# Sample tile first through the mixer, its experts beside the prompt's mixer, the prompt's experts at the end

## The chip, the cores and the metric

One core of a Trainium2 chip. The metric is the device time of one execution in microseconds (us); lower is better.

## The reference

One layer of a network is applied to 256 tokens of a prompt and, separately, to 8 streams of 16 new tokens each (128 tokens, the "sample") that have a cache of 128 positions and a recurrent state. Everything is float32. Cut to what matters:

```python
mix, state = token_mixer(x, pos, past, w_in, ...)      # projections, sparse attention, conv + SSD branch, gates, w_out
h = layer_norm(DN_ALPHA * x + mix, ln1_g, ln1_b)
h = layer_norm(DN_ALPHA * h + peer(h, peer_wq, ...), ln2_g, ln2_b)

def peer(x, ...):                                      # 8 heads x 16 experts of 16384, per token
    q = (x @ wq); s1, s2 = q_halves @ keys1.T, keys2.T
    v1, i1 = top_k(s1, 16); v2, i2 = top_k(s2, 16)     # then top 16 of the 256 sums
    act = gelu(einsum('td,thkd->thk', x, u[expert]))
    return einsum('thk,thkd->td', gate * act, v[expert])
```

Both token sets use the same weights. The outputs are also the new keys, values, convolution rows and SSD states.

## The kernel before

The 384 tokens are three tiles of 128: tiles 0 and 1 are the prompt, tile 2 is the sample. `Pass PR` is the prompt's two tiles, `Pass ST` the sample's one.

**The mixer** (`mixer(q)`, a function of each engine's program) goes through phases: start (transposes of x), conv, dt, qkv, tails, rope, attention, ya, ssd, z, yT, ym, gates, mixedT, out, hT, wq, scores. A product phase takes weights in tiles of 1024 by 512 (2 MB; conv 1024 by 384, 1.5 MB) through two buffers `wbuf`, which SyncE refills as TensorE is done with each. One weight tile makes 16 matmul records a token tile (L792; L833 in conv, L1104 in out). In the prompt's mixer one of the two gates turns is made early, in the attention phase: `early_gates` (L878). In the sample's ssd phase SyncE brings 16 chunks of the old state through two buffers `sst` (L583) and stores the new ones (L579); a buffer is refilled when its store has landed.

**The experts.** A token tile has 128 expert columns (8 heads by 16). Per column, GpSimd gathers a row of u for each of the 128 tokens (L653, 512 KB) and a row of v (L658, 512 KB); VectorE makes the dot product with h (L1489, in the tail L2021); ScalarE the gelu and a diagonal matrix of the weights; TensorE multiplies the diagonal by the v rows in two matmuls of 512 columns (L726, L727: two records each), which add up in two PSUM banks.

A block is two columns (`WB`), with four slots for u and four for v. One **tick** takes VectorE and ScalarE on by a block, and TensorE by the block two before. Ticks are called at named places of a mixer by `steps.at(place)`, in the same order on each engine; `TICKS_AT` says how many at each place.

**The picks.** `pick(t, half, pause)` (VectorE, L1944 to L2004) finds the experts of four heads of a tile; `pause` is called at eight points in it. `idx_ready` lets GpSimd gather.

**The order before.** First `mixer(PR)` with no ticks. Then `mixer(ST)` with 115 ticks in it: its start and conv phases hold the four picks of the prompt with their ticks, and the later phases take the rest, so the experts of both prompt tiles (128 blocks) run beside the sample's mixer. Then `pick(2, 0)` and `pick(2, 1)` with the last ticks. Then the **tail**: the sample's 128 columns in 16 turns of eight columns (`PB`), with eight slots for u and eight for v, and `finish(2)`, the last layer norm.

GpSimd's gathers copy their indices to `islot` first, and wait on a semaphore against a register that counts up (L651 to L657).

## Time and profile before

| | us |
|---|---|
| median of 3 runs | 2185.1 |
| lowest, highest run | 2184.1, 2194.3 |
| span of the profiled execution | 2197.0 |

| engine | busy us | share |
|---|---|---|
| TensorE matmul | 1744.4 | 79% |
| VectorE | 1086.9 | 49% |
| ScalarE | 435.3 | 20% |
| GpSimd | 843.3 | 38% |
| DMA | 563.39 MB | mean 256 GB/s |

Busy shares are means over stages that have different limits: the prompt's mixer ends at 642 us, the sample's at about 1700 us, the first dot product of the tail is at 1816 us. The span is read from the first to the last instruction of the profiled execution; it is 11.9 us above the median of the runs.

### The profile page before, as it was taken

The numbers are of one execution on the slowest core, as the hardware profiler recorded it, in microseconds if no ns is written. First come the engines' busy times: TensorE is split into PE (matmuls) and PEld (weight loads), VectorE is DVE, ScalarE is ACT, GpSimd is POOL, SyncE is SP. The second block draws the span as 40 slices with busy tenths as digits, with TensorE's granted clock in tenths as the row PEclk, the third lists the DMA queues.
The fourth block names the chain that finished last, engine by engine and source line by source line (L and its number), as shares of the span: only waits on it lengthen the run. The fifth ranks groups of instructions, "written<-read, shape, count | busy, mean of one in ns | idle before, by whom it ended". The sixth has DMA issues, their size and how long they took to land.

```text
span 2197.0 us, 17908 instructions
## 1 busy us (share of the span) xinstructions
PE 1744.4 (79%) x5473; PEld 909.0 (41%) x5473; DVE 1086.9 (49%) x2606; ACT 435.3 (20%) x1031; POOL 843.3 (38%) x840
## 2 busy tenths in 40 slices
PE   7998888899888666787789778777989675766765
PEld 6844565444457222334445334333434222322322
DVE  3516456202147999535553645443142995343452
ACT  1211311201021111130332222114121122112111
POOL 0000000000003665554653554444143667777773
PEclk9999888999999988998889888889999988888888
DMA  6432011433359998996877897879898889999995
GB/s 203 168 137 105 8 70 54 178 134 115 133 171 339 351 315 285 335 375 226 276 267 276 298 314 253 274 264 372 288 388 288 311 311 345 368 361 353 364 363 224
DMA packets 220760, 563.39 MB, mean 256 GB/s; under 512 B 19770, under 2 KB 70394, under 8 KB 220250
## 3 DMA queue, kind: packets, MB, share of 16 engines
q0 software_dynamic: 112352, 408.88, 51.5%
q1 hardware_dynamic: 108050, 152.58, 20.3%
q10 hardware_dynamic: 288, 1.05, 0.1%
q8 instruction: 36, 0.59, 0.1%
q14 instruction: 34, 0.28, 0.0%
HBM read 550.23 MB, written 12.23 MB: 256 GB/s over the span
## 4 chain that ended last, share of the span: by engine, by line
PE 49%; DVE 19%; DMA 12%; issue 9%; POOL 5%; ACT 4%; another core or an unknown queue 1%; POOLq 0%; SPq 0%; DVEq 0%; ACTq 0%
PE bank L792 18%; PE bank L726 7%; PE bank L727 6%; PE bank L833 5%; DVE BIG L1489 4%; DMA wbuf<-in_w_in_dram 4%; ACT BIG L1164 3%; POOL BIG L658 3%; DMA out_s_ssm_dram<-BIG 3%; PE bank L772 2%; POOL BIG L653 2%; DMA BIG<-in_peer_v_dram,small 2%; PE bank L1104 2%; DMA BIG<-in_peer_u_dram,small 2%; DVE BIG L1947 2%
## 5 line engine op out<-in xcount | busy, mean ns | idle before, releaser
L726 PE MATMUL bank<-BIG 128*128 128x512 f32 x768 | 454.9, 677 | 267.5 <-DMA BIG<-in_peer_v_dram,small 117.6
L653 POOL DMA_INDIRECT BIG<-in_peer_u_dram,small x384 | 407.2, 1060 | 475.3 <-DVE small L1489 354.1
L658 POOL DMA_INDIRECT BIG<-in_peer_v_dram,small x384 | 409.1, 1065 | 194.6 <-issue 111.0
L792 PE MATMUL bank<-wbuf,BIG 128*128 128x512 f32 x992 | 435.1, 598 | 12.9 <-DMA wbuf<-in_w_in_dram 7.1
L727 PE MATMUL bank<-BIG 128*128 128x512 f32 x768 | 431.1, 645 | 0.0
L726 PEld LDWEIGHTS bank<-BIG 128*128 128x128 f32 x768 | 156.1, 215 | 488.1 <-issue 424.6
L1489 DVE CUSTOM_DVE_ANT_0 BIG<-BIG 128x1024 f32<-128x1024 f32 x256 | 303.9, 1221 | 14.4 <-DMA BIG<-in_peer_u_dram,small 12.6
L792 PEld LDWEIGHTS bank<-wbuf,BIG 128*128 128x128 f32 x992 | 189.1, 192 | 253.9 <-issue 235.0
L727 PEld LDWEIGHTS bank<-BIG 128*128 128x128 f32 x768 | 162.3, 211 | 216.1 <-issue 216.1
L2021 DVE CUSTOM_DVE_ANT_0 BIG<-BIG 128x1024 f32<-128x1024 f32 x128 | 156.3, 1226 | 182.5 <-DMA BIG<-in_peer_u_dram,small 137.0
L1164 ACT ACTIVATE BIG<-cst,small 128x128 f32<-128x128 f32 x384 | 127.7, 392 | 470.2 <-DVE small L1484 345.1
L1164 ACT ACTIVATE BIG<-bank 128x512 f32<-128x512 f32 (+8 forms) x211 | 103.1, 510 | 491.3 <-PE bank L772 175.4
L772 PE MATMUL bank<-cst,BIG 128*128 128x128 f32 (+3 forms) x551 | 92.5, 323 | 104.4 <-DMA BIG<-in_state_ssm_dram 48.6
L833 PE MATMUL bank<-BIG,wbuf 128*128 128x256 f32 (+1 forms) x768 | 133.6, 338 | 17.6 <-DMA wbuf<-in_w_in_dram 12.7
L833 PEld LDWEIGHTS bank<-BIG,wbuf 128*128 128x128 f32 x768 | 121.7, 200 | 30.0 <-DMA wbuf<-in_w_in_dram 11.9
L772 PEld LDWEIGHTS bank<-cst,BIG 128*128 128x128 f32 (+3 forms) x551 | 72.4, 162 | 140.3 <-DMA BIG<-in_state_ssm_dram 55.2
L1164 ACT ACT_TABLE_LOAD x85 | 109.1, 1283 | 50.3 <-PE bank L833 31.5
L1164 ACT ACTIVATE small<-small 128x2 f32<-128x2 f32 (+3 forms) x152 | 31.0, 205 | 431.4 <-DVE small L2021 137.0
L666 POOL COPY small<-BIG 128x8 uint32 (+1 forms) x32 | 11.4, 358 | 228.5 <-DVEq L1994 228.5
L1812 DVE SCALAR_TENSOR_TENSOR BIG<-BIG,small,bank 128x128 f32<-128x128 f32 x128 | 36.0, 343 | 94.6 <-PE bank L1051 92.8
L625 POOL DMA_DIRECT2D out_p_ssm_dram<-BIG x1 | 1.2, 1173 | 199.0 <-ACT BIG L1164 199.0
L1164 ACT ACTIVATE BIG<-BIG 128x1024 f32<-128x1024 f32 (+2 forms) x42 | 30.4, 754 | 202.7 <-DVEq L1903 136.0
(186 smaller groups left out, 1274.8 us busy)
## 6 DMA issues: line engine op xcount, KB each, us to landing
wbuf<-in_w_in_dram SPq DMA_DIRECT2D x24, 2048.0 KB
wbuf<-in_w_in_dram SPq DMA_DIRECT2D x16, 1536.0 KB
wbuf<-in_w_ssm_br_dram SPq DMA_DIRECT2D x8, 2048.0 KB
wbuf<-in_peer_wq_dram SPq DMA_DIRECT2D x8, 2048.0 KB
wbuf<-in_w_attn_br_dram SPq DMA_DIRECT2D x4, 2048.0 KB
wbuf<-in_w_out_dram SPq DMA_DIRECT2D x4, 2048.0 KB
BIG<-in_state_ssm_dram SPq DMA_DIRECT2D x16, 512.0 KB, 6.1
out_s_ssm_dram<-BIG SPq DMA_DIRECT2D x16, 512.0 KB
```

The lines of the kernel that those rows point to most:

```text
L653: pool.indirect_dma_start(slot, None, table_u, bass.IndirectOffsetOnAxis(ap=idx, axis=0)).then_inc(u_in[j], 16)
L658: pool.indirect_dma_start(slot, None, table_v, bass.IndirectOffsetOnAxis(ap=idx, axis=0)).then_inc(v_in[j], 16)
L726: mm(acc[0][:, :], dg[:, j, :], slots[j][:, 0:512], start=False, stop=False, skip_group_check=True)
L727: mm(acc[1][:, :], dg[:, j, :], slots[j][:, 512:1024], start=False, stop=False, skip_group_check=True).then_inc(used, 1)
L772: return nc.tensor.transpose(dst, src, ids)
L792: last = mm(dst[:, :], lhs(b, k, toks[t]), wbuf[b][:, k, :], start=(k == 0), stop=(k == KC - 1))
L833: last = mm(dst[:, 0:q.tok], wbuf[b][:, k, j * P:(j + 1) * P], q.xT[:, k, :], start=(k == 0), stop=(k == KC - 1))
L1104: last = mm(dst[:, :], q.xT[:, k, toks[t]], wbuf[b][:, k, :], start=(k == 0), stop=(k == KC - 1))
L1164: return nc.scalar.activation(o, i, func, **kw)
L1489: nc.vector.tensor_tensor_reduce(uslot[slot], uslot[slot], htile(k // BLOCKS), 1.0, 0.0, ALU.mult, ALU.add, dots[k % 2][:, j:j + 1]).then_ ...
L1947: own(nc.vector.max_index(idx[:, at], val[:, at], s))
L2021: nc.vector.tensor_tensor_reduce(uslot8[j], uslot8[j], hS, 1.0, 0.0, ALU.mult, ALU.add, dots8[:, j:j + 1]).then_inc(dot8_done, 1)
```

## The change

`mixer(ST)` now runs first and has no ticks. Then `mixer(PR)` runs with 57 ticks at its places: `pick(2, 0)` and `pick(2, 1)` are at its start, so the ticks are those of the sample's 64 blocks. `pick(0, 0)` with eight ticks follows. The tail has 32 turns of eight columns, for both prompt tiles; `pick(0, 1)` and `finish(2)` stand ahead of it, `pick(1, 0)` and `pick(1, 1)` after its 4th and 8th turn, `finish(0)` after the 18th, none with ticks. `early_gates` is gone: the gates phase makes both turns. Small loads and the prompt's stores move from GpSimd's queue to SyncE's. GpSimd's gathers are written out, take their indices from `eidx` and wait for constants. Loops of the mixers are written out.

```diff
-PROMPT_BLOCKS = 2 * BLOCKS
-TICKS = PROMPT_BLOCKS + 3
+TICKS = BLOCKS + 2
 PB = 8
+TURNS = P // PB
 PICK_STEPS = 8
-
-TICKS_AT = dict(pick=1, conv=1, dt=1, qkv=1, tails=2, rope=1, keys=2, item1=2, item2=1, item3=1, ya=1,
-                select=1, xbt=2, seg=1, state=1, group=1, y=1, z=1, yT=1, ym=0, gates=1, mixedT=1, out=1, hT=1, wq=1,
-                scores=2)
+ORDER = {2: 0, 0: 1, 1: 2}
+
+TICKS_AT = dict(pick=(1,), conv=(1,), dt=(0,), qkv=(1, 0, 1, 1), tails=(0,), rope=(1,), keys=(1,), select=(1,),
+                item1=(0,), item2=(1, 0), item3=(0,), ya=(1,), xbt=(0,), seg=(0,), y=(1,), z=(1,), yT=(1,), ym=(1,),
+                gates=(1,), mixedT=(1,), out=(0, 1), hT=(1,), wq=(1, 0), scores=(0,))
 
 
...
-        PR, ST = Pass(0, (0, 1)), Pass(1, (2,))
...
+        ST, PR = Pass(0, (2,)), Pass(1, (0, 1))
...
-            for q in (PR, ST):
-                if q.streams:
-
+            for q in (ST, PR):
...
             table_u, table_v = a["peer_u"][0], a["peer_v"][0]
 
-
-            want_u, want_v = pool.alloc_register("want_dots"), pool.alloc_register("want_used")
-            pool.reg_mov(want_u, 1)
-            pool.reg_mov(want_v, 1)
-            pool.sem_inc(dot_done, SLOTS)
-            pool.sem_inc(v_used, SLOTS)
-
-            def gather_u(slot, j, idx, done=dot_done):
-                pool.wait_ge(done, want_u)
-                pool.reg_add(want_u, want_u, 1)
-                pool.indirect_dma_start(slot, None, table_u, bass.IndirectOffsetOnAxis(ap=idx, axis=0)).then_inc(u_in[j], 16)
-
-            def gather_v(slot, j, idx, used=v_used):
-                pool.wait_ge(used, want_v)
-                pool.reg_add(want_v, want_v, 1)
-                pool.indirect_dma_start(slot, None, table_v, bass.IndirectOffsetOnAxis(ap=idx, axis=0)).then_inc(v_in[j], 16)
-
-            def v_rows(g, b):
-                for j in range(WB):
-                    gather_v(vslot[b % 2 * WB + j], b % 2 * WB + j, islot[g][:, b * WB + j:b * WB + j + 1])
-
-            def rows(g, at, with_v):
-
-                own(pool.tensor_copy(islot[g], eidx[:, at:at + 4 * WB] if isinstance(at, int) else eidx[:, ds(at, 4 * WB)]))
-                own.settle()
-                for b in range(4):
-                    for j in range(WB):
-                        gather_u(uslot[b % 2 * WB + j], b % 2 * WB + j, islot[g][:, b * WB + j:b * WB + j + 1])
-                    if with_v or b >= 2:
-                        v_rows(g if b >= 2 else 1 - g, (b - 2) % 4)
+            def gather(table, slot, col, done):
+                pool.indirect_dma_start(slot, None, table, bass.IndirectOffsetOnAxis(ap=eidx[:, col:col + 1], axis=0)).then_inc(done, 16)
+
 
             pool.wait_ge(idx_ready, 1)
-            for g in range(2):
-                rows(g, g * 4 * WB, g > 0)
-            turn_rows = 2 * 4 * WB
-            half_turns = P // 2 // turn_rows
-            for n in range(4):
-                first, times = (turn_rows, half_turns - 1) if n == 0 else (n * P // 2, half_turns)
-                pool.wait_ge(idx_ready, n + 1)
-                with loop(pool, times, (own.step, 2)) as i:
-                    for g in range(2):
-                        rows(g, i * turn_rows + (first + g * 4 * WB), True)
-            for b in (2, 3):
-                v_rows(1, b)
-
-            pool.wait_ge(idx_ready, 5)
-
-            pool.sem_inc(dot8_done, 2 * P + PB)
-            pool.sem_inc(v8_used, 2 * P + PB)
-
-            def rows8(b, at, slots):
-                if slots[0] == 0:
-                    own(pool.tensor_copy(islot8[b], eidx[:, at:at + PB] if isinstance(at, int) else eidx[:, ds(at, PB)]))
-                    own.settle()
+            for b in range(BLOCKS + 2):
+                if b == BLOCKS // 2:
+                    pool.wait_ge(idx_ready, 2)
+                if b < BLOCKS:
+                    for j in range(b % 2 * WB, b % 2 * WB + WB):
+                        if b >= 2:
+                            pool.wait_ge(dot_done, WB * (b - 2) + j % WB + 1)
+                        gather(table_u, uslot[j], 2 * P + b * WB + j % WB, u_in[j])
+                c = b - 2
+                if c >= 0:
+                    for j in range(c % 2 * WB, c % 2 * WB + WB):
+                        if c >= 2:
+                            pool.wait_ge(v_used, WB * (c - 2) + j % WB + 1)
+                        gather(table_v, vslot[j], 2 * P + c * WB + j % WB, v_in[j])
+
+
+            pool.wait_ge(idx_ready, 3)
+            pool.wait_ge(sb_filled, before[2, "end"][1])
+
+            def rows8(n, slots):
                 for j in slots:
-                    gather_u(uslot8[j], slot_sem[j], islot8[b][:, j:j + 1], dot8_done)
+                    if n:
+                        pool.wait_ge(dot8_done, PB * (n - 1) + j + 1)
+                    gather(table_u, uslot8[j], n * PB + j, u_in[slot_sem[j]])
                 for j in slots:
-                    gather_v(vslot8[j], slot_sem[j], islot8[b][:, j:j + 1], v8_used)
-
-            rows8(0, 2 * P, range(PB - SLOTS))
-
-            pool.wait_ge(dot_done, SLOTS + 2 * P)
-            pool.wait_ge(v_used, SLOTS + 2 * P)
-            rows8(0, 2 * P, range(PB - SLOTS, PB))
-            rows8(1, 2 * P + PB, range(PB))
-            half_turns = P // PB // 4
-            for first, times in ((2 * P + 2 * PB, half_turns - 1), (2 * P + P // 2, half_turns)):
-                with loop(pool, times, (own.step, 2)) as i:
-                    for b in range(2):
-                        rows8(b, i * (2 * PB) + (first + b * PB), range(PB))
-                pool.wait_ge(idx_ready, 6)
+                    if n:
+                        pool.wait_ge(v8_used, PB * (n - 1) + j + 1)
+                    gather(table_v, vslot8[j], n * PB + j, v_in[slot_sem[j]])
+
+            rows8(0, range(PB - SLOTS))
+
+            pool.wait_ge(dot_done, P)
+            pool.wait_ge(v_used, P)
+            rows8(0, range(PB - SLOTS, PB))
+            for n in range(1, 2 * TURNS):
+                if n % (TURNS // 2) == 0:
...
             def tick(k):
 
                 b = k - 2
-                if b in (0, BLOCKS):
-                    open_sums(b // BLOCKS)
-                if 0 <= b < PROMPT_BLOCKS:
+                if b == 0:
+                    open_sums(2)
+                if b >= 0:
                     pe.wait_ge(diag_ready, b + 1)
                     for j in range(b % 2 * WB, b % 2 * WB + WB):
-                        expert_rows(diag, v_used, j, vslot, (v_in[j], 16 * (b // 2 + 1)))
-                if b in (BLOCKS - 1, PROMPT_BLOCKS - 1):
-                    close_sums()
+                        expert_rows(2, diag, v_used, j, vslot, (v_in[j], 16 * (b // 2 + 1)))
+                if b == BLOCKS - 1:
+                    close_sums(2)
 
...
+                    if not q.first and half >= 4:
                         step("pick")
...
+                if q.first:
+                    time_steps()
+                    phase("qkv")
+                    products("qkv", 2, x_part, vf, vbank)
+                else:
+                    for _ in range(2):
+                        step("pick")
+                    time_steps()
+                    for _ in range(2):
+                        step("pick")
+                    phase("qkv")
+                    product("qkv", 0, x_part, vf, vbank)
+                    for _ in range(4):
+                        step("conv")
+                    product("qkv", 1, x_part, vf, vbank)
+                    for _ in range(4):
+                        step("conv")
+                    step("dt")
+                    for _ in range(2):
+                        step("qkv")
+                    products("qkv", 1, x_part, vf, vbank)
 
 
...
-                phase("early")
-                if not q.streams:
-                    early_gates(0)
...
-                products("gates", 2 if q.streams else 1, x_part, vf, vd, vbank)
+                phase("ym")
+                products("ym", 2, lambda b, k, tok: q.yTv[:, 8 * b + k, tok], vf, vbank)
...
             own(nc.vector.memset(zero, 0.0))
+            mixer(ST)
             mixer(PR)
-            mixer(ST)
+            pick(0, 0, lambda place: steps.at("pick"))
             places.append(list(steps.seen))
-            for half in range(2):
-                pick(2, half, lambda place: steps.at("pick"))
             steps.run(TICKS)
-
-            landed = [Count(u_in[s], start=2 * P // SLOTS if s < SLOTS else 0, step=16) for s in slot_sem]
-            gelu_c, w_c = Count(gelu_done, start=PROMPT_BLOCKS), Count(w_ready, start=PROMPT_BLOCKS)
-            with loop(dve, P // PB, (gelu_c, 1), (w_c, 1), *((c, 1) for c in landed)) as i:
-                for j in range(PB):
-                    landed[j].take(dve)
-                    nc.vector.tensor_tensor_reduce(uslot8[j], uslot8[j], hS, 1.0, 0.0, ALU.mult, ALU.add,
-                                                   dots8[:, j:j + 1]).then_inc(dot8_done, 1)
-                gelu_c.take(dve)
-                w_c.give(tt(w88, gl8, gate[:, ds(i * PB + 2 * P, PB)], ALU.mult))
+            pick(0, 1, lambda place: None)
             finish(2)
+
+            landed = [Count(u_in[s], start=P // SLOTS if s < SLOTS else 0, step=16) for s in slot_sem]
+            gelu_c, w_c = Count(gelu_done, start=BLOCKS), Count(w_ready, start=BLOCKS)
+
+            def blocks(t, first, times):
+                with loop(dve, times, (gelu_c, 1), (w_c, 1), *((c, 1) for c in landed)) as i:
+                    for j in range(PB):
+                        landed[j].take(dve)
+                        nc.vector.tensor_tensor_reduce(uslot8[j], uslot8[j], htile(t), 1.0, 0.0, ALU.mult, ALU.add,
+                                                       dots8[:, j:j + 1]).then_inc(dot8_done, 1)
+                    gelu_c.take(dve)
+                    w_c.give(tt(w88, gl8, gate[:, ds(i * PB + (t * P + first * PB), PB)], ALU.mult))
+
+            blocks(0, 0, 4)
+            pick(1, 0, lambda place: None)
+            blocks(0, 4, 4)
+            pick(1, 1, lambda place: None)
+            blocks(0, 8, TURNS - 8)
+            blocks(1, 0, 2)
+            finish(0)
+            blocks(1, 2, TURNS - 2)
+            finish(1)
...
```

## Rows read from the trace of the kernel before

**Rows 1.** Windows of the prompt's mixer: stretch, length, busy us of PE, PEld, DVE, ACT, POOL, granted clock, DMA share, GB/s.
```profile
16.50:160.00 143.50, 143.47 (x545) 102.26 (x546) 52.48 (x118) 23.75 (x41) 0.00 (x0) 0.99 0.46 159
160.00:256.40 96.40, 78.76 (x369) 49.04 (x367) 58.43 (x155) 30.75 (x99) 3.80 (x7) 0.91 0.21 72
...
285.50:370.00 84.50, 64.75 (x362) 50.76 (x360) 62.08 (x124) 16.32 (x23) 0.00 (x0) 0.83 0.07 26
370.00:642.00 272.00, 249.91 (x676) 120.21 (x676) 55.22 (x109) 41.71 (x85) 5.61 (x9) 0.96 0.40 141
```

**Rows 2.** Windows of the sample's mixer with the prompt's ticks, and of the tail.
```profile
712.00:900.00 188.00, 127.32 (x233) 49.90 (x232) 174.14 (x519) 34.23 (x96) 120.81 (x118) 0.87 0.91 320
950.00:1187.00 237.00, 191.16 (x775) 103.83 (x774) 115.60 (x236) 61.77 (x161) 128.42 (x124) 0.90 0.78 279
1187.00:1480.00 293.00, 223.35 (x728) 114.59 (x727) 153.15 (x352) 65.75 (x146) 136.88 (x128) 0.85 0.83 278
1480.00:1700.00 220.00, 196.59 (x485) 88.80 (x484) 65.76 (x127) 56.10 (x110) 74.34 (x76) 0.97 0.92 337
1828.60:2168.30 339.70, 233.90 (x481) 99.24 (x481) 148.15 (x253) 59.12 (x151) 243.32 (x247) 0.86 0.96 359
```

**Rows 3.** Timeline of PE in the sample's z phase: start, us, line, count.
```profile
1480.65 7.03 PE L792 MATMUL bank<-wbuf,BIG 128*128 128x512 f32 x16
1487.51 1.02 PE L726 MATMUL bank<-BIG 128*128 128x512 f32 x2
...
1490.95 7.03 PE L792 MATMUL bank<-wbuf,BIG 128*128 128x512 f32 x16
```

**Rows 4.** Timeline of PE at the sample's conv, two turns and the next.
```profile
644.01 10.98 PE L833 MATMUL bank<-BIG,wbuf 128*128 128x128 f32 x96 [1.02 <-DVE BIG L1503]
659.27 12.38 PE L833 MATMUL bank<-BIG,wbuf 128*128 128x128 f32 x96 [4.28 <-DMA wbuf<-in_w_in_dram]
```

**Rows 5.** Windows about one weight load of the prompt's mixer, issued at 412.45.
```profile
402.00:404.00 2.00, 2.00 (x6) 0.91 (x5) 0.00 (x0) 0.00 (x0) 0.00 (x0) 1.00 1.05 410
412.40:420.00 7.60, 7.60 (x20) 3.30 (x19) 1.44 (x4) 1.19 (x2) 0.00 (x0) 1.00 0.81 276
420.00:424.00 4.00, 4.00 (x11) 1.85 (x10) 1.34 (x3) 0.00 (x0) 0.00 (x0) 1.00 0.00 0
```

**Rows 6.** Timeline of SP, PE and DVE at two chunks of state.
```profile
1247.51 0.37 SPq L583 DMA_DIRECT2D BIG<-in_state_ssm_dram  x1
1247.92 0.58 SPq L579 DMA_DIRECT2D out_s_ssm_dram<-BIG  x1
...
1251.77 1.10 PE L772 MATMUL bank<-cst,BIG 128*128 128x128 f32 x8 [2.14 <-DMA BIG<-in_state_ssm_dram]
...
1253.11 0.37 SPq L583 DMA_DIRECT2D BIG<-in_state_ssm_dram  x1
...
1257.53 0.38 SPq L579 DMA_DIRECT2D out_s_ssm_dram<-BIG  x1
```

**Rows 7.** Timeline of PE in the prompt's attention: the two early gates.
```profile
163.44 13.90 PE L878 MATMUL bank<-wbuf,BIG 128*128 128x512 f32 x32
...
192.84 14.86 PE L878 MATMUL bank<-wbuf,BIG 128*128 128x512 f32 x32
```

**Rows 8.** Timeline of DVE: first instruction of `pick(2, 0)`, and of `pick(2, 1)`.
```profile
1708.46 0.48 DVE L1944 MAX8 BIG<-BIG 128x8 f32<-128x128 f32 x2
...
1764.46 0.49 DVE L1944 MAX8 BIG<-BIG 128x8 f32<-128x128 f32 x2
```

**Rows 9.** Page, groups of instructions: a tick's dot product on DVE.
```profile
L1489 DVE CUSTOM_DVE_ANT_0 BIG<-BIG 128x1024 f32<-128x1024 f32 x256 | 303.9, 1221 | 14.4 <-DMA BIG<-in_peer_u_dram,small 12.6
```

**Rows 10.** Timeline of the tail: first dot product, first and last turn on PE, output.
```profile
1816.13 1.23 DVE L2021 CUSTOM_DVE_ANT_0 BIG<-BIG 128x1024 f32<-128x1024 f32 x1 [0.26 <-issue]
...
1828.64 2.07 PE L726 MATMUL bank<-BIG 128*128 128x512 f32 x2 [16.90 <-ACT BIG L1164]
...
2168.27 2.07 PE L726 MATMUL bank<-BIG 128*128 128x512 f32 x2 [9.00 <-ACT BIG L1164]
...
2193.95 0.36 SPq L606 DMA_DIRECT2D out_y_sample_dram<-BIG  x1
```

**Rows 11.** Timeline of POOL in the tail: two gathers and the copy of indices.
```profile
2006.48 0.94 POOL L658 DMA_INDIRECT BIG<-in_peer_v_dram,small  x1 [0.30 <-issue]
2007.72 0.94 POOL L658 DMA_INDIRECT BIG<-in_peer_v_dram,small  x1 [0.30 <-issue]
2008.67 0.20 POOL L695 COPY small<-BIG 128x8 uint32 x1
2009.65 0.96 POOL L653 DMA_INDIRECT BIG<-in_peer_u_dram,small  x1 [0.79 <-POOL small L695]
```

More of the change, by code:

```diff
@@ L128, in at @@
     def at(self, place):
+        share = TICKS_AT[place]
+        self.run(share[self.seen.count(place) % len(share)])
         self.seen.append(place)
-        self.run(TICKS_AT[place])
 class Count:
@@ L534, in whole @@
                     pass
-            for q in (PR, ST):
-                if q.streams:
+            for q in (ST, PR):
+                if not q.first:
                     load_x(sp, q, q.x1, x_in)
@@ L854, in mixer @@
-                step("dt")
+                for half in range(8):
+                    b = half % 2
+                    loaded[b].take(pe)
+                    for j in range(3):
+                        dst = sbank()
+                        for k in range(KC):
+                            last = mm(dst[:, 0:q.tok], wbuf[b][:, k, j * P:(j + 1) * P], q.xT[:, k, :],
+                                      start=(k == 0), stop=(k == KC - 1))
+                        sf.give(last)
+                    if not q.first and half >= 4:
+                        step("pick")
@@ L856, in x_part, with time_steps @@
                 def x_part(b, k, tok):
                     return q.xT[:, k, tok]
-                products("qkv", 2, x_part, vf, vd, vbank)
+                def time_steps():
+                    phase("dt")
+                    pe.wait_ge(wdt_in, 16)
+                    pe.wait_ge(const_in, 32)
+                    for t in q.tiles:
+                        dst = sbank()
+                        for k in range(KC):
+                            last = mm(dst[:, 0:SH], q.xT[:, k, toks[t]], wdt[:, k, :], start=(k == 0), stop=(k == KC - 1))
+                        sf.give(last)
@@ L980, in mixer @@
                         turn_q(nt, O_QI if nv == KVH else nv * REP * HD)
-                    if m == 1 and not q.streams:
-                        early_gates(1)
-                        assert vf.n == before[0, "attention"][0] + EARLY
                     step("item2")
@@ L1113, in mixer @@
                 step("hT")
-                products("wq", 2, x_part, sf, sd, sbank)
+                phase("wq")
+                products("wq", 2, x_part, sf, sbank)
                 phase("keysT")
-                if not q.streams:
+                if q.first:
                     pe.wait_ge(keys_in, 32)
@@ L1494, in mixer @@
             def mixer(q):
-                step = steps.at if q.streams else (lambda place: None)
+                step = (lambda place: None) if q.first else steps.at
                 L = {t: q.tiles.index(t) for t in q.tiles}
@@ L1601, in mixer @@
                 step("dt")
-                for i in turns(dve, q.streams, 2, (vf, 2 * nt), (vd, 2 * nt)):
+                for i in range(2):
                     for b in range(2):
@@ L1870, in mixer @@
                 step("yT")
-                for i in turns(dve, q.streams, 2, (vf, 2 * nt), (vd, 2 * nt)):
+                for i in range(2):
                     for b in range(2):
```

574 lines of the change are left out of this document (258 added, 316 removed).

## The prediction

> **What bounds the kernel now.** I read the two sets of windows first, then the timeline of TensorE (PE) and SyncE (SP), the timeline of VectorE (DVE), and the tail. Three stages have three limits. The prompt's mixer, alone, is PE's: from the first conv matmul at 16.5 us to 642, PE idles 59 us, and the DMA engines are 7 to 46% busy [rows 1]. The sample's mixer with the prompt's ticks (642 to 1700) is near two limits at once: PE 68 to 89% busy, DMA 78 to 92% [rows 2]. The tail is DMA's: 96% busy, while PE waits 106 of 340 us [rows 2]. One turn of the tail takes (2168.27 - 1828.64)/15 = 22.65 us [rows 10]; it moves 16 gathers of 0.524 MB, 8.39 MB, so 370 GB/s, where PE needs 8 x 1.715 = 13.7 us (below). So an expert column costs 2.83 us in the tail, and only 1.715 us of PE where other work has time for its gathers. The reader should ask of the change which columns move from a place where they are cheap to one where they are dear.
>
> **The change, as a sum.** Before, 256 columns were mixed in and 128 stood in the tail; after, 128 and 256. And before, it was the large mixer that ran alone; after, it is the small one. I build the new span from four parts.
>
> *A. Sample mixer alone, with no ticks.* A product of one token tile takes PE 6.86 us (1480.65 to 1487.51) and a tick 3.43 us (1487.51 to the next product at 1490.95, less its rounding) [rows 3]. A weight load issued at 412.4 has landed by 420, 7.6 us [rows 5], longer than the 6.86 us that PE spends on the other buffer: (6.86 + 7.6)/2 = 7.2 to 7.4 us a product when nothing else covers it.
> - Start to the first conv matmul: 15 us (16.5 before, with twice the x to load) [rows 1].
> - Conv: eight turns of 5.5 us (10.98 for two), with 4.3 us of waiting where the cache's loads stood in the queue ahead [rows 4]; the constant table and the caches now both stand there. 55.
> - dt and qkv: 2 + 4 x 7.3 = 31.
> - tails, rope, attention, ya: 237 us before with 29 ticks [rows 2]; less 29 x 3.43 = 99 this is 138. PE idled 46 of the 237 us, and of the waits some were for gathers that are gone; I take off a little over half of the 46: 112.
> - ssd: a chunk's chain is load 4.3 (1247.5 to 1251.8), work 5.8 (1251.8 to the store at 1257.5), store to next load 5.2 (1247.9 to 1253.1), 15.2 us for a buffer, two buffers: 7.6 a chunk [rows 6]. Per group two chunks are prefetched; 27 us for four, 13 for the rest of the group; four groups and 10 to 15 ahead: 170. From the other side: 293 less 30 ticks is 190 [rows 2].
> - z to wq: 220 before with 17 ticks, less 58 = 162 [rows 2]; the waits that ticks covered come back, about 10: 172 with scores.
>
> A = 15 + 55 + 31 + 112 + 170 + 172 = 555 us. Bounds: 515 (attention and ssd with shorter waits) and 600 (138 for attention, 190 for ssd).
>
> *B. Prompt mixer with 57 ticks.* Alone 625.5 us from first conv matmul to end [rows 1]. Ahead of it PE waits for x to be copied, behind two of the pick's pieces: +10. `early_gates` filled holes in the attention phase with 13.9 and 14.9 us of matmuls [rows 7]; its time there stays (rope and the selection are DVE's) and 28 us come back in the gates phase. The ticks: the first two have no matmuls, 55 x 3.43 = 189; three of them fall into the holes that the gates left, -10; pick(0, 0) may start ahead of the second tile's scores, -7. The picks themselves lie beside conv: DVE needs some 90 us for two picks with eight ticks, 49 for conv and 21 for its ticks, and PE by then has 176 us of work. B = 625.5 + 10 + 28 + 189 - 10 - 7 = 835. Bounds: 790 (ticks go into the 59 us in which PE idles [rows 1]) and 860 (each tick's two dot products, 2 x 1.22 us [rows 9], lengthen DVE's part in attention and ssd, where DVE is 61 and 73% busy [rows 1]).
>
> *C. Between.* pick(0, 0) with eight ticks: 1764.46 - 1708.46 = 56 us [rows 8]. pick(0, 1) has no ticks: 56 less eight of 2.6 us and 2 of waiting, 33. finish(2): 7. C = 96. Only the gathers for 16 slots lie beside it.
>
> *D. Tail.* From first dot product to first turn on PE 12.5, 31 turns of 22.65 = 702, and from the last turn's start to the end of the span 2197.0 - 2168.3 = 28.7 [rows 10]: 743. The picks of tile 1 now stand in it with no ticks, 33 us each. When DVE leaves, eight v gathers of this turn, then eight u and eight v of the next may still be issued: 24 x 1.42 = 34 us of DMA work. So each costs about 2 us; if that cover is gone, 33. D = 747. Queued behind DVE in a pick are u gathers on GpSimd, which wait for slots, and behind those the v gathers, and PE.
>
> The written-out gathers drop the copy of indices (1 us a turn) [rows 11] and perhaps the 0.3 us between gathers. GpSimd needs 16 x 1.25 + 1 = 21 us a turn, less than 22.65, and DMA hides it: nothing is gained, unless GpSimd paces the turn. Loops written out: PE's products ran with no gap in the loops (143.47 busy of 143.5) [rows 1], so nothing there. Small loads moved to SP's queue add 1 or 2 us each in front of weights that are prefetched: nothing.
>
> Sum: 555 + 835 + 96 + 747 = 2233 us of span, against 2197.0 before: +36. The span stood 11.9 us above the median of the runs, so I predict **2221 us**, 1.6% slower.
>
> **Rivals.**
> - *Ticks vanish in the prompt mixer's idle time.* PE idles 59 us there [rows 1], 37 of it in attention and ssd. For it: a tick can start when PE waits. Against: the places of ticks are fixed in the program, and DVE's share of the tick stands in its own chain. It would take 45 off B: 2176, no change that can be told.
> - *GpSimd, not DMA, paces the tail* (ends on the other side). For it: 21 of 22.65 us are GpSimd's own issue time, and weight loads have moved 410 GB/s [rows 5, 11]. With constants a turn would take 8.39/0.410 = 20.5 us, 2.15 less, over 32 turns -69: 2152, faster. Against: 96% DMA share at 359 GB/s [rows 2]. It decides from 1.5 us a turn (48 us in all) on. The Trainium skill (DMA: Bandwidth & Descriptors, Where 436 GB/s comes from) names a fabric ceiling of about 435 GB/s and says that between HBM and SBUF a limit of about 358 binds; by the first a turn would be 19.3 us, by the second 23.4. The trace, at 370 in the tail, is near the second, but its 410 for a weight load is above it.
> - *The picks in the tail are not hidden*: 2 x 33 - 4 = +62, 2283. For it: u slots are only eight. Against: the count of 24 gathers above.
> - *The sample mixer alone is slower still*: short bursts with waits leave PE at the lower of its clocks (granted 0.83 in the prompt's ssd [rows 1]), and each load's wait is seen. A = 600: 2266.
>
> **How the numbers follow.** Differences within 0.5% (10.9 us) of 2185.1 are about what a measurement of this kernel can't tell from no change. Forecast 0.55, own range 2190 to 2250; ticks vanish 0.18; GpSimd paces 0.08; picks not hidden 0.08; slower mixer 0.11. The range 2172 to 2283 leaves out GpSimd's case and the far ends of the others. Slower than 2196: most of the forecast (0.53), picks and mixer (0.19), a little of the first rival: 0.74. Within: 0.15. Faster: 0.11, GpSimd's case and the lower end of the first.
>
> **What would show it.** The prompt's first conv matmul near 565 us; the end of its mixer near 1390; the first dot product of the tail near 1485; turns of 22.6 us to the end, with two gaps under 5 us after the 4th and the 8th. A turn under 21.5 us, a sample mixer under 515 us, or a tick that adds under 2.7 us to the prompt's mixer would make me wrong to the fast side; DMA idle for 30 us at each pick of the tail to the slow side.

## The result, and the profile after

The changed kernel takes 2221.6 us at the median of four runs (2213.1 to 2232.2), against 2184.6 in the kernel before beside it: a ratio of 1.0191, with a 95% interval of 1.013 to 1.025. It is slower. The forecast was 2221 us. That the figures meet is partly luck. Of the parts, B was too low and A, C and D too high, and D itself holds two errors of opposite sign. The span came out 16 us below the forecast; but the profiled execution stood 4.7 us below the median, where the forecast took 11.9 us above it, as before, and these 16.6 us cancel the 16.

| term | forecast | measured | where it is read |
|---|---|---|---|
| A, sample mixer alone | 555 | 543.7 | first instruction of `pick(2, 0)` |
| B, prompt mixer with ticks | 835 | 867.9 | 1411.61 - 543.70 |
| C, between | 96 | 91.6 | 1503.16 - 1411.61 |
| D, tail | 747 | 713.7 | 2216.9 - 1503.16 |
| span | 2233 | 2216.9 | |

The timelines of VectorE (DVE) and TensorE (PE) in the kernel after give the marks of the table: the first instruction of `pick(2, 0)`, the same of `pick(0, 0)`, the first dot product of the tail, and the first and last turn on PE. The kernel before has such marks in [rows 8] and [rows 10].

```profile
543.70 0.49 DVE L1868 MAX8 BIG<-BIG 128x8 f32<-128x128 f32 x2
1411.61 0.49 DVE L1868 MAX8 BIG<-BIG 128x8 f32<-128x128 f32 x2
1503.16 1.22 DVE L1951 CUSTOM_DVE_ANT_0 BIG<-BIG 128x1024 f32<-128x1024 f32 x1
1515.66 2.07 PE L656 MATMUL bank<-BIG 128*128 128x512 f32 x2 [47.43 <-ACT BIG L1101]
2189.41 1.12 PE L656 MATMUL bank<-BIG 128*128 128x512 f32 x2 [4.29 <-ACT BIG L1101]
```

Windows of the kernel after, with the columns of [rows 1]: the prompt mixer's start, conv, dt and qkv; attention; ya; ssd; z to scores; the stage between; the tail.

```profile
543.70:775.30 231.60, 209.30 (x695) 129.85 (x693) 161.02 (x463) 34.83 (x92) 86.17 (x77) 0.97 0.73 261
775.30:900.50 125.20, 93.11 (x377) 54.90 (x375) 77.27 (x195) 57.16 (x143) 43.69 (x40) 0.82 0.54 185
900.50:936.50 36.00, 35.97 (x81) 15.96 (x82) 7.48 (x14) 3.04 (x7) 5.56 (x5) 0.96 0.37 133
936.50:1056.00 119.50, 95.17 (x426) 63.17 (x424) 80.94 (x163) 43.94 (x65) 38.26 (x35) 0.86 0.46 156
1056.00:1411.61 355.61, 336.86 (x848) 155.54 (x848) 94.89 (x173) 74.96 (x152) 89.92 (x78) 0.97 0.63 227
1411.61:1503.16 91.55, 44.50 (x121) 20.18 (x120) 84.67 (x292) 15.67 (x37) 41.82 (x40) 0.80 0.64 229
1503.16:2216.90 713.74, 511.77 (x1036) 215.86 (x1036) 393.00 (x809) 124.49 (x322) 504.10 (x496) 0.85 0.94 367
```

The tail holds the surprise. ScalarE (ACT) makes one gelu a turn, so its timeline in the kernel after counts the turns, here around the first pick in the tail:

```profile
1571.30 0.21 ACT L1101 ACTIVATE small<-small 128x8 f32<-128x8 f32 x1 [17.40 <-DVE small L1951]
1614.39 0.21 ACT L1101 ACTIVATE small<-small 128x8 f32<-128x8 f32 x1 [8.97 <-DVE small L1951]
1628.80 0.21 ACT L1101 ACTIVATE small<-small 128x8 f32<-128x8 f32 x1 [10.02 <-DVE small L1951]
1652.93 0.21 ACT L1101 ACTIVATE small<-small 128x8 f32<-128x8 f32 x1 [16.16 <-DVE small L1951]
1673.41 0.21 ACT L1101 ACTIVATE small<-small 128x8 f32<-128x8 f32 x1 [16.10 <-DVE small L1951]
```

A steady turn is 20.48 us (1652.93 to 1673.41), and stays so to within 0.1 us for most of the tail; before it was 22.65 on the mean [rows 10], and uneven: between its gelus, from the third turn on, 21.4 to 25.4 us. The execution that was profiled before stood 11.9 us above the median, so a usual turn there was somewhat shorter. The window of the kernel after over nearly 14 turns, the second below, has 410 GB/s, where the tail before had 359 [rows 2]. The first window is the pick's last 11 us.

```profile
1595.00:1606.00 11.00, 0.00 (x0) 0.00 (x0) 9.88 (x21) 1.54 (x2) 0.00 (x0) 0.50 0.42 168
1860.00:2140.00 280.00, 224.10 (x447) 94.51 (x446) 141.44 (x238) 51.47 (x131) 213.51 (x219) 0.85 1.03 410
```

From 1571.30 to 1652.93 are three turns and the pick: 81.6 us, where three turns are 61.4. The pick cost 20.2 us; the second, by the same reckoning, 18.8. The forecast gave them 2 each. The timeline of GpSimd (POOL) in the kernel after, from the last gather that it could still issue, says why:

```profile
1593.70 0.94 POOL L602 DMA_INDIRECT BIG<-in_peer_v_dram,BIG  x1 [0.30 <-issue]
1606.60 1.68 POOL L602 DMA_INDIRECT BIG<-in_peer_u_dram,BIG  x1 [11.97 <-DVE small L1951]
1608.59 1.99 POOL L602 DMA_INDIRECT BIG<-in_peer_u_dram,BIG  x1 [0.30 <-issue]
1610.88 1.99 POOL L602 DMA_INDIRECT BIG<-in_peer_u_dram,BIG  x1 [0.30 <-issue]
1613.17 1.99 POOL L602 DMA_INDIRECT BIG<-in_peer_u_dram,BIG  x1 [0.30 <-issue]
```

GpSimd waited 12 us for VectorE to free a u slot. Then its gathers, 1.24 us apart elsewhere, came 1.9 to 2.3 us apart until eleven were issued.

### The profile page after: what moved, and what is told of

It reads as the page before. It is cut to its first block, busy times and chain, and to the rows that moved or that the text cites. A ratio compares the mean times of both kernels' runs of the same rounds, so it can differ in the third digit from the quotient of the medians.

```text
span 2216.9 us, 16426 instructions
## 1 busy us (share of the span) xinstructions
PE 1743.0 (79%) x5473; PEld 917.1 (41%) x5473; DVE 1087.6 (49%) x2554; ACT 438.5 (20%) x996; POOL 812.5 (37%) x776
## 4 chain that ended last, share of the span: by engine, by line
PE 51%; DVE 21%; DMA 10%; POOL 7%; ACT 5%; issue 5%; SPq 0%; DVEq 0%; ACTq 0%; POOLq 0%
PE bank L715 18%; PE bank L656 8%; POOL BIG L602 7%; PE bank L657 7%; PE bank L761 5%; DMA BIG<-in_peer_u_dram,BIG 4%; ACT BIG L1101 4%; DVE BIG L1435 3%; DMA wbuf<-in_w_in_dram 3%; PE bank L699 2%; PE bank L1034 2%; DVE BIG L1871 2%; DVE BIG L1868 1%; DMA out_s_ssm_dram<-BIG 1%; PE bank L855 1%
## 5 line engine op out<-in xcount | busy, mean ns | idle before, releaser
L602 POOL DMA_INDIRECT BIG<-in_peer_u_dram,BIG x384 | 427.8, 1114 | 1173.0 <-DVEq L1921 577.9
L656 PE MATMUL bank<-BIG 128*128 128x512 f32 x768 | 449.0, 669 | 260.3 <-ACT BIG L1101 236.0
L715 PE MATMUL bank<-wbuf,BIG 128*128 128x512 f32 x1056 | 463.5, 597 | 11.1 <-DMA wbuf<-in_w_in_dram 4.7
L602 POOL DMA_INDIRECT BIG<-in_peer_v_dram,BIG x384 | 381.7, 994 | 201.7 <-PE bank L657 111.5
L657 PE MATMUL bank<-BIG 128*128 128x512 f32 x768 | 423.5, 635 | 0.0
L715 PEld LDWEIGHTS bank<-wbuf,BIG 128*128 128x128 f32 x1056 | 200.7, 191 | 267.1 <-issue 247.7
L1101 ACT ACTIVATE BIG<-bank 128x512 f32<-128x512 f32 (+5 forms) x211 | 102.9, 510 | 472.3 <-PE bank L761 160.2
L699 PE MATMUL bank<-cst,BIG 128*128 128x128 f32 (+3 forms) x551 | 92.6, 322 | 107.3 <-DMA BIG<-in_state_ssm_dram 29.2
L761 PE MATMUL bank<-BIG,wbuf 128*128 128x128 f32 (+1 forms) x768 | 133.3, 338 | 24.5 <-DMA wbuf<-in_w_in_dram 15.0
L1101 ACT ACT_TABLE_LOAD x98 | 125.7, 1283 | 31.7 <-PE bank L715 29.2
L1101 ACT ACTIVATE small<-small 128x2 f32<-128x2 f32 (+4 forms) x104 | 21.3, 207 | 540.7 <-DVE small L1951 480.2
L1101 ACT ACTIVATE BIG<-BIG 128x512 f32<-128x512 f32 (+2 forms) x42 | 30.3, 754 | 265.3 <-DVEq L1826 107.8
L1783 DVE TENSOR_TENSOR BIG<-BIG 128x512 f32<-128x512 f32 x12 | 8.3, 692 | 76.6 <-ACT BIG L1101 76.6
```

The lines of the kernel that those rows point to most:

```text
L602: pool.indirect_dma_start(slot, None, table, bass.IndirectOffsetOnAxis(ap=eidx[:, col:col + 1], axis=0)).then_inc(done, 16)
L656: mm(acc[t][0][:, :], dg[:, j, :], slots[j][:, 0:512], start=False, stop=False, skip_group_check=True)
L657: mm(acc[t][1][:, :], dg[:, j, :], slots[j][:, 512:1024], start=False, stop=False, skip_group_check=True).then_inc(used, 1)
L699: return nc.tensor.transpose(dst, src, ids)
L715: last = mm(dst[:, :], lhs(b, k, toks[t]), wbuf[b][:, k, :], start=(k == 0), stop=(k == KC - 1))
L761: last = mm(dst[:, 0:q.tok], wbuf[b][:, k, j * P:(j + 1) * P], q.xT[:, k, :], start=(k == 0), stop=(k == KC - 1))
```

## The experiments

Each run's ratio is to the kernel before, run beside it on the same chip; "turn" is the spacing of the gelus in the tail. The kernel before had medians of 2181 to 2186 us in these runs.

### The gathers alone, in the order of before

**e1: constants, written out, indices from `eidx`.**

```diff
-                pool.wait_ge(done, want_u)
-                pool.reg_add(want_u, want_u, 1)
+                pool.wait_ge(done, want[0])
+                want[0] += 1
...
-                with loop(pool, times, (own.step, 2)) as i:
+                for i in range(times):
...
-                    gather_u(uslot8[j], slot_sem[j], islot8[b][:, j:j + 1], dot8_done)
+                    gather_u(uslot8[j], slot_sem[j], eidx[:, at + j:at + j + 1], dot8_done)
```

> One part of the change alone, in the kernel before: GpSimd's gathers are written out, wait on constants and take their indices from eidx (no copies); order, ticks, weights and early gates stay. The tail's turn was 22.65 us before and 20.48 after the change. Theory A (GpSimd's own time between gathers made the tail's turn long; the transfers can go at 410 GB/s): the turn of this tail falls to 20.5 us, 15 x 2.17 = -33 us, and the mixer stage with ticks, where DMA is 78 to 92% busy, falls by 0 to 30: 2125 to 2155 us. Theory B (the faster turn of the changed kernel comes with its other buffers, its other order or its prompt tiles, not with the gathers): the turn stays at 22.65 and the time at 2185.

Measured: 2158.4 us, ratio 0.989 (0.984 to 0.993); the last eleven turns are all 20.48 or 20.49 us. The time is 3 us above theory A's range and the turn is the one that it named. Theory A stands: the fast turn needs neither the new order nor the new slots. The stage with ticks gained little: the first instruction of `pick(2, 0)` came at 1703.8 instead of 1708.5 [rows 8].

**e2: the same, but the copies of indices stay.** The edit is e1 without its last pair of lines.

> As the run with constants in the kernel before, but each group's indices are still copied to islot by GpSimd first, with the wait for the copy. Theory A1 (the copy and the wait for it cost the time): no gain over before, 2185 us, turn 22.65. Theory A2 (the wait against a register, its count and the loop cost it): the whole gain is here too, turn 20.5 us and 2125 to 2155.

Measured: 2160.2 us, 0.990 (0.987 to 0.994), turn 20.48; again a few us above the range. The copy is not the cause. Its timeline of POOL, which answers to [rows 11], shows what became of its price: 0.27 us of waiting behind it, where there had been 0.79.

```profile
2020.94 0.94 POOL L656 DMA_INDIRECT BIG<-in_peer_v_dram,small  x1 [0.30 <-issue]
2021.89 0.20 POOL L693 COPY small<-BIG 128x8 uint32<-128x8 uint32 x1
2022.35 0.96 POOL L651 DMA_INDIRECT BIG<-in_peer_u_dram,small  x1 [0.27 <-POOL small L693]
```

**e3: the changed kernel with the copies put back in its tail.**

```diff
             def rows8(n, slots):
+                if slots[0] == 0:
+                    own(pool.tensor_copy(islot8[n % 2], eidx[:, n * PB:n * PB + PB]))
+                    own.settle()
...
-                    gather(table_u, uslot8[j], n * PB + j, u_in[slot_sem[j]])
+                    gather(table_u, uslot8[j], n * PB + j, u_in[slot_sem[j]], islot8[n % 2][:, j:j + 1])
```

The gathers of v take their indices from the copy in the same way.

> The changed kernel with one part undone: in the tail each turn's eight indices are copied to islot first, with the wait; constants stay. If the copy is the cause (A1): turn 22.65, 31 x 2.17 = +67 over 2221.6, so 2289. If the register waits or the loop are (A2): turn 20.5, and 2222. If it is half of each, in between; the copy shows as 1 us a turn if it only adds its own length to GpSimd's: 21.5 and 2253.

Measured: 2234.6 us, 1.0237 (1.018 to 1.029). Most turns are 20.48, with 21.1 to 22.1 in a stretch of six from the 17th on. That is 13 us over the changed kernel, a fifth of what A1 asked; A2 asked for none. In the traces only half of the difference lies between the first and last gelu of the tail (681.8 us against 673.7); 8.6 us stand ahead of the tail's first dot product (1511.71 against 1503.16), where nothing but the first copy is new. The rest fits a GpSimd that has next to no time to spare with the copy and makes up a disturbance slowly; no run tested that.

**e5: register waits and copies kept, the tail's loop run once, with its turns written out.**

```diff
-                with loop(pool, times, (own.step, 2)) as i:
-                    for b in range(2):
-                        rows8(b, i * (2 * PB) + (first + b * PB), range(PB))
+                with loop(pool, 1, (own.step, 2 * times)):
+                    for i in range(times):
+                        for b in range(2):
+                            rows8(b, i * (2 * PB) + (first + b * PB), range(PB))
```

> The kernel before; only GpSimd's loop over the tail's turns is written out (14 turns in loops that run once), register waits, counts and index copies stay. Constants and written-out gathers together brought the turn of before from 22.65 to 20.48 us, with the copy or without. If the loop's jump is what cost (a gather stood 1.2 to 4.0 us behind a gap that no engine of the kernel released, in six of 16 turns): the turn is 20.5 to 21 us here and the time 2150 to 2160. If the register waits and their counts cost it: turn 22 to 22.7 and 2185.

Measured: 2185.0 us, 1.0005 (0.997 to 1.004), turns 21.5 to 22.7. The gaps of 1.2 to 4.0 us that the kernel before had in six turns were gone from this trace, but for one in its first turns, and the median was the same, so loop and gaps were at most a small part of the 24 us that e1 gained. The traces alone would mislead here: first to last gelu took 328.2 us, against 338.7 in that of the kernel before, whose execution stood 11.9 us above its median. What e2 has and this lacks is the wait on a constant, and behind the copy the 0.79 us of before are still there with the loop gone:

```profile
2009.84 0.96 POOL L653 DMA_INDIRECT BIG<-in_peer_u_dram,small  x1 [0.79 <-POOL small L695]
```

**e9: the kernel before, shorter dot products in its tail.**

```diff
-                    nc.vector.tensor_tensor_reduce(uslot8[j], uslot8[j], hS, 1.0, 0.0, ...
+                    nc.vector.tensor_tensor_reduce(uslot8[j][:, 0:256], uslot8[j][:, 0:256], hS[:, 0:256], 1.0, 0.0, ...
```

> The kernel before; in its tail the dot products take 256 of the 1024 elements (so three quarters of each of the sample's gelu arguments are missing); gathers, registers and loops as they were. GpSimd's gathers there took 1.12 to 1.9 us instead of 0.94 in one of six cases, and in the changed kernel's trace 1.6 to 2.0 us whenever VectorE ran its 1.15 us dot products back to back. Theory L (a gather can't do its work while such a dot product runs; with the register waits GpSimd sets the pace and can't make it up): turn 20.5 to 21.2 us instead of 22.65, 2155 to 2165. Rival (the register waits cost it by their own length, whatever VectorE does): turn 22 to 22.7, 2185.

Measured: 2148.0 us, 0.985 (0.976 to 0.994), turns of 20.4 to 21.0 and one of 21.6, with every register wait, copy and loop in place. The windows of 1860 to 2100 in three kernels, in this order: constants and copies (e2), register waits with the turns written out (e5), and this one.

```profile
1860.00:2100.00 240.00, 186.00 (x382) 78.13 (x380) 119.17 (x202) 43.29 (x110) 183.38 (x199) 0.92 1.03 410
```

```profile
1860.00:2100.00 240.00, 173.57 (x347) 73.38 (x346) 109.53 (x187) 43.29 (x110) 182.22 (x184) 0.86 0.99 377
```

```profile
1860.00:2100.00 240.00, 184.33 (x366) 77.31 (x365) 41.92 (x198) 47.23 (x120) 177.72 (x198) 0.88 1.02 405
```

The fifth busy column is POOL. In e5 it spends 182.2 us on 184 operations, 0.99 each, copies included; here 177.7 on 198, 0.90. In these 240 us, 36 of e5's 172 gathers took over 1.05 us, of e2's 187 only four, and here two of 185. Two delays add up: GpSimd's own minimum of 15 x 1.24 + 1.93 = 20.5 us a turn (gathers, and 2007.72 to 2009.65 for the last of them, copy and wait [rows 11]), already level with the 20.48 of the transfers, and the gathers that dot products lengthen. With either removed the turn is 20.5 or close to it.

### The picks in the tail

**e6: both ahead of the tail.**

```diff
-            blocks(0, 0, 4)
             pick(1, 0, lambda place: None)
-            blocks(0, 4, 4)
             pick(1, 1, lambda place: None)
-            blocks(0, 8, TURNS - 8)
+            blocks(0, 0, TURNS)
```

Here and in e10 and e12, ScalarE's part of the picks is moved to match.

> The changed kernel; pick(1, 0) and pick(1, 1) stand ahead of the tail instead of after its 4th and 8th turn. In the changed kernel's trace the two picks lengthen the tail by 20.2 and 18.9 us. If that is their whole price, ahead of the tail they cost 33 each with only the first gathers beside them: 2 x 33 - 39 = +27, 2249. As the prediction had it (2 us each in the tail): +62, 2284. If a pick in the tail costs all its length: 2222, no change.

Measured: 2253.1 us, 1.034 (1.028 to 1.040): 31 us over the changed kernel, where 27 was worked out. So the tail hid some 30 of the picks' 66 us, and the forecast's 62 of 66 are refuted.

**e11: short dot products in the changed kernel's tail.** The edit is that of e9.

> The changed kernel; in its tail the dot products take 256 of 1024 elements (so three quarters of the prompt's gelu arguments are missing). Steady turns stay at 20.48 us if the transfers set them (410 GB/s). After a pick, gathers took 2.0 to 2.3 us apart until eight or eleven were issued. If that is the dot products running back to back (theory L), they are 1.24 to 1.4 us apart here and each pick costs 8 to 9 us less, 2222 - 17 = 2205 in all; if it is something of the gathers' own after a pause (the queue's restart), they are as slow as before, and 2222.

Measured: 2207.4 us, 1.011 (1.002 to 1.021), 14 less than the changed kernel where 17 was worked out. With two executions the interval meets that of the changed kernel (1.013 to 1.025), so the trace has to carry the reading. Steady turns 20.48 as before, so those are the transfers'. The gathers after the pick, in its timeline of POOL:

```profile
1606.59 0.94 POOL L602 DMA_INDIRECT BIG<-in_peer_u_dram,BIG  x1 [11.17 <-DVE small L1951]
1607.83 1.07 POOL L602 DMA_INDIRECT BIG<-in_peer_u_dram,BIG  x1 [0.30 <-DVE small L1951]
1609.20 0.94 POOL L602 DMA_INDIRECT BIG<-in_peer_u_dram,BIG  x1 [0.31 <-issue]
```

They are 1.24 and 1.37 apart at once. The three turns with a pick shrink from 81.6 and 80.3 to 74.6 and 72.7 us, by 7.1 and 7.5. The other 13.1 and 11.3 us of the two picks remain, and most of that is the wait for the first u slot, 11.2 us at the first pick.

**e10: the picks' eight pieces spread over the turns.**

```diff
-            blocks(0, 0, 4)
-            pick(1, 0, lambda place: None)
-            blocks(0, 4, 4)
-            pick(1, 1, lambda place: None)
-            blocks(0, 8, TURNS - 8)
+            pick(1, 0, lambda place: blocks(0, place, 1))
+            pick(1, 1, lambda place: blocks(0, 8 + place, 1))
```

> The changed kernel; the eight pieces of pick(1, 0) stand each ahead of one of the tail's turns 1 to 8, those of pick(1, 1) ahead of turns 9 to 16, instead of 33 us at a stretch after turns 4 and 8. VectorE needs 10 us of a turn of 20.48 for its dot products, so a piece of 2 to 7 us fits: both picks hidden, 2222 - 39 = 2183, every turn 20.5 us. Rival (any work of VectorE in the tail delays the freeing of u slots, and the gathers behind it): 4 us a turn, no gain, 2222 or above.

Measured: 2191.2 us, 1.0045 (1.001 to 1.008): 30 us less than the changed kernel, where 39 was hoped for. The turns with pieces are 20.45 to 21.75 after the start. Between 1530 and 1860 us GpSimd has no wait for a u slot that the view of waits lists, where the changed kernel has two of 12 us; so most of the price was that of a stretch, not of VectorE's work.

### The ticks and the early gates

**e7: half of a tick's matmuls.**

```diff
-                mm(acc[t][0][:, :], dg[:, j, :], slots[j][:, 0:512], start=False, stop=False, skip_group_check=True)
+                if t < 2:
+                    mm(acc[t][0][:, :], dg[:, j, :], slots[j][:, 0:512], start=False, stop=False, skip_group_check=True)
```

> The changed kernel; TensorE leaves out the first of the two matmuls of each of the sample's 128 expert columns (so the sample's first 512 features lack the experts); the tail is whole. If each tick in the prompt's mixer costs what it takes of TensorE, 55 x 1.715 = 94 us less, less 8 x 1.7 that stand in pick(0, 0) where DVE sets the pace: 2222 - 94 = 2128. If ticks in conv, attention and ssd cost DVE's time (about half of them): 2222 - 50 = 2172.

Measured: 2190.5 us, 1.004 (1.001 to 1.008), so 31 less than the changed kernel, a third of the 94. Both theories missed. The same stages as in the windows above, of this kernel:

```profile
548.77:776.88 228.11, 193.24 (x627) 122.13 (x625) 159.54 (x460) 34.90 (x91) 87.33 (x76) 0.90 0.74 263
776.88:894.00 117.12, 75.80 (x341) 46.96 (x339) 78.07 (x199) 56.93 (x143) 44.77 (x40) 0.80 0.60 203
894.00:927.11 33.11, 33.11 (x72) 14.58 (x73) 5.94 (x11) 2.87 (x6) 4.49 (x4) 0.94 0.36 129
927.11:1048.45 121.34, 88.54 (x393) 62.32 (x392) 82.52 (x167) 43.84 (x65) 40.91 (x34) 0.80 0.46 156
1048.45:1378.18 329.73, 304.99 (x772) 141.62 (x772) 94.92 (x173) 74.93 (x152) 90.56 (x78) 0.95 0.68 245
```

Each tick spares TensorE 1.715 us. Of what it was spared, z to scores (19 ticks) gives back 25.9 of 32.6 us, ya (two) 2.9 of 3.4, attention (nine) 8.1 of 15.4, the start (17) 3.5 of 29.2, and ssd (eight) nothing of 13.7. TensorE's waits at the start, in the views of waits of the kernel after and then of this one:

```profile
PE bank L656 <- DMA BIG<-in_peer_v_dram,BIG: 10.8, 5, 3.0
```

```profile
PE bank L658 <- DMA BIG<-in_peer_v_dram,BIG: 24.3, 6, 6.2
```

These waits grew by 13.5 us. The other half of what did not come back is the clock. At the start TensorE was busy 209.3 us; less 29.2 that would be 180.1, and it was 193.2, at a granted clock of 0.90 against 0.97 (180.1 x 0.97/0.90 = 194, an estimate from these rows). In ssd it is 81.5 worked out and 88.5 measured, at 0.80 against 0.86. So this run is not the changed kernel with cheaper ticks alone: its remaining matmuls ran slower, and what the ticks' matmuls cost at an equal clock it does not show.

**e8: short dot products in the ticks.**

```diff
-                        nc.vector.tensor_tensor_reduce(uslot[slot], uslot[slot], hS, 1.0, 0.0, ALU.mult,
+                        nc.vector.tensor_tensor_reduce(uslot[slot][:, 0:256], uslot[slot][:, 0:256], hS[:, 0:256], 1.0, 0.0, ALU.mult,
```

> The changed kernel; DVE's dot products in the ticks take 256 of the 1024 elements (so the sample's gelu arguments lack three quarters of the sum); the tail is whole. About 0.8 us less per dot product, 128 of them, 102 us of DVE. If the ticks cost TensorE's time alone: nothing but the 16 dots in pick(0, 0), -13: 2209. If DVE sets the pace at the start (two picks, conv and ticks) and in attention and ssd: 30 to 50 us less, 2170 to 2190.

Measured: 2204.1 us, 1.012 (1.006 to 1.018), 17 less. From the first instruction of `pick(2, 0)` (548.58) to that of `pick(0, 0)` (1409.23) it gained 7.3 us; attention gained 7.6, the start and ssd nothing. Another 7.2 lie in the stage between. So at the prompt mixer's start the dot products are not the price, and halving the matmuls gave back 3.5 us. In the kernel after, the view of VectorE's waits between 544 and 775 us names another candidate:

```profile
DVE small L1430 <- ACT small L1101: 31.6, 4, 15.2
```

VectorE waits for the gelu of its first real ticks. ScalarE has those ticks in its program behind conv's banks, and TensorE had its first one only at 628 us, after seven of the eight conv half-turns. From 643 to 734 VectorE then works with hardly a gap, conv chunks and dot products in turn, and the rows of v arrive at its pace. This chain is read from the trace and is not shown as the cause; no run changed the order on ScalarE.

**e4: the kernel before without early gates.**

```diff
-                if not q.streams:
-                    early_gates(0)
...
-                    if m == 1 and not q.streams:
-                        early_gates(1)
...
-                products("gates", 2 if q.streams else 1, x_part, vf, vd, vbank)
+                products("gates", 2, x_part, vf, vd, vbank)
```

> One part of the change alone, in the kernel before: early_gates is taken out, and the gates phase of the prompt's mixer makes both turns. Prediction's step: the holes in attention stay and 28 us come back: 2213. Rival: attention gets shorter by the 28 us that PE spent there on gates (they were on its path), and the time is 2185.

Measured: 2202.3 us, 1.010 (1.006 to 1.014), so +21 (13 to 29 by the interval) against a forecast of +28. In its timeline ya's products begin at 251.89 us, against 256.4 before, so attention gave back 4.5 of the 28.

### What helped, together

**e12: the order of before, the gathers of e1, and the last pick spread over the tail.**

```diff
-            for half in range(2):
-                pick(2, half, lambda place: steps.at("pick"))
+            pick(2, 0, lambda place: steps.at("pick"))
             steps.run(TICKS)
...
+            pick(2, 1, lambda place: blocks(place, 1))
+            blocks(8, 8)
```

> The kernel before with two parts that paid: gathers that wait on constants (2158 with them alone) and the last pick, pick(2, 1), spread over the tail in eight pieces, one ahead of each of the turns 1 to 8; its eight ticks run at a stretch ahead of the tail. Before, pick(2, 1) with its ticks took 52 us ahead of the tail; eight ticks alone need 8 x 4 gathers x 1.28 = 41 us of transfers, and the first piece, 4 us, stands ahead of the first turn: 52 - 45 = 7 us less, 2151. If the pieces delay the u slots: 2158 or above. If the ticks alone go at TensorE's pace, 3.4 us each: 20 us less, 2138.

Measured: 2153.1 us, 0.990 (0.986 to 0.993). Against the kernel before this is a gain; against e1 (0.989) the intervals cover each other, and nothing is shown for the spread pick here. Both versions beat both kernels.

## Why the prediction came out as it did

- **Direction and order.** Right. Both e1 and the changed kernel have the new gathers, and the ratio of their ratios is 1.0191/0.9887 = 1.031: order, ticks and the missing early gates cost some 66 us, the gathers gave about 24 back in the old order. The forecast had the whole change at +36 and the gathers at nothing, which is why its sum fits and its split does not.
- **A, 555 against 543.7.** Ssd took 155 us, not 170, and attention to ya 109, not 112; conv, from first matmul to end, took 63, not 55. All of it is within the bounds of 515 to 600. The rival of a mixer that is slower still (600) is refuted.
- **B, 835 against 868.** The step that prices a tick at its 3.43 us of TensorE held from z to scores, where it was near the trace. By rows of before and ticks at 3.43 us that stage is 272 + 28 + 19 x 3.43 - 7 = 358 [rows 1]; it took 355.6. It failed at the start (10 + 143.5 + 17 x 3.43 = 212 against 231.6), in attention (96.4 + 9 x 3.43 - 10 = 117 against 125.2) and in ssd (84.5 + 8 x 3.43 = 112 against 119.5). There a tick costs more than its matmuls. Short dot products gave 7.6 us back in attention and nothing in ssd or at the start (e8), so the reason behind the upper bound holds in one stage of the two that it named, and 868 is above that bound (860). What the rest is stays open: e7 halved the matmuls but lowered the clock, and the chain at the start is read, not tested. The rival that ticks vanish in TensorE's idle time is refuted: the mixer became 33 us longer, not 45 shorter, than the sum, and a tick added (868 - 646)/55 = 4.0 us by the sum's own other terms, where under 2.7 was the sign for the rival.
- **The early gates.** Right in mechanism, 28 against 21 in e4, in the order of before.
- **C.** Right: 52 and 33 us for the picks, 7 for `finish(2)`.
- **D, the turn.** The step that failed is "and DMA hides it: nothing is gained, unless GpSimd paces the turn". GpSimd did pace it. The rival gave this 0.08 and 20.5 us a turn, and the turn was 20.48; a turn under 21.5 was the prediction's own sign of being wrong to the fast side. I had summed GpSimd's time to 21 us and taken the rest of 22.65 for transfers; a DMA share of 0.96 at 359 GB/s [rows 2] looked like a limit, though 1.05 at 410 stood in [rows 5]. The term was 31 x 2.17 = 67 us too high.
- **D, the picks.** The step "the count of 24 gathers" failed: from 1571.30, when the pick began, to 1593.70 GpSimd issued the 18 gathers that its slots allowed, and those were used up 12 us before VectorE came back. Then came slow gathers, which no step had. Cost 20.2 + 18.8 against 4, so 35 us too low: the picks' rival, at 33 each, was about as far off on the other side. Start and end of the tail were right: 12.5 us from the first dot product to TensorE's first turn, 27.5 from the last turn to the end of the span; and 31 x 20.48 + 39 = 674 is what lies between the two turns (1515.66 to 2189.41).
- **Cancelling.** -11 (A), +33 (B), -4 (C), -67 and +35 (D), and -2 of small terms, make -16 of span, and +16.6 come from where the profiled execution stood to the median. Neither was foreseen.

That the register waits cost the turn follows from e2 and e5 by exclusion. Seen directly are 0.5 us a turn behind the copy (0.79 against 0.27). Which instruction of the sequence takes it wasn't separated, since a gather that waits on a register outside a loop wasn't tried.

## What to carry to other kernels

A busy share near one is no bound while another row of the same trace shows a higher rate: compare the GB/s, and add up the issuing engine's own time a turn before a wait is called the transfer's. When two paces lie within 1% of each other (20.48 and 20.5 us here), a small further cost on one of them sets the pace of the whole, and any of several cures works. A long stretch of other work on the engine that frees a ring's slots costs what exceeds the slots, and then the slow start behind it (12 and 7 us here); cut into pieces of a few us, one a turn, most of it is hidden (30 of 39 us).

## What the runs showed of the hardware

- **A plateau of 409.6 GB/s.** 16 gathers of 0.524 MB in 20.48 us are 409.6 GB/s. Four kernels (after, e1, e2, e10) held that turn. The Trainium skill (DMA: Bandwidth & Descriptors, Where 436 GB/s comes from) says that about 358 binds between HBM and SBUF; this trace disagrees, at 410 for 280 us. Its fabric ceiling of 435 was not reached here either.
- **A gather waits for a dot product.** After a pick, gathers came up to 2.29 us apart, which is two dot products of 1.145 us (1606.25 to 1607.39 and on), and 1.24 to 1.37 once the dot products were short (e11). During the pick itself, with VectorE busy 22.4 of 24 us from 1571 to 1595, nearly all of it on operations of up to 256 elements a partition, they stayed at 0.94 us but for one of 1.15. The Trainium skill (SBUF — State Buffer, Who interferes with whom) has a rule that fits: an instruction of VectorE with two SBUF inputs contends with one of GpSimd that reads SBUF. The trace agrees for gathers, which read their indices there. No run moved the indices or gave the dot products another input, so that the ports are the cause is not shown here.
- **TensorE's clock in the pick.** The granted clock is 0.50 from 1595 to 1606 us, where TensorE did nothing, so the lower level of 1.2 GHz; in e7, where TensorE has less to do, it is 0.90 at the prompt mixer's start against 0.97, 0.80 in ssd against 0.86, and 0.95 from z to scores against 0.97; the busy time of the matmuls that are left grew to match at the start and in ssd.
